# Gate products of the RG-LRU block: one full-precision product, or three products of rounded parts

## The chip, the cores and the metric

The kernel runs on the 8 cores of one Trainium2 chip. Each core takes 64 of the 512 prompt tokens (with everything before them, where the recurrence needs it) and one of the 8 sample sequences, 72 rows of its own in all, and reads all weights from memory by itself. The metric is the device time of the slowest core in microseconds. The engines of a core work side by side and wait for each other by semaphores: the matmul engine (TensorE, PE in the profile; PEld is its weight load), VectorE (DVE), ScalarE (ACT), SyncE (SP, which here only issues transfers) and GpSimd (POOL, hardly used).

## The reference, cut to what matters

One decoder layer: a combined input projection, sliding-window attention beside a recurrent branch, an output projection and an MLP. The change touches the gates of the recurrent branch:

```python
xc, conv_new = causal_conv(xr, conv_prev, conv_w[l], conv_b[l])      # four taps, per channel

def rg_lru(x, pos, h0, w_a, b_a, w_x, b_x, lam):
    xb = xf.reshape(B, T, N_LRU_BLOCKS, LRU_BLOCK)                     # 8 blocks of 128 channels
    gate_a = jax.nn.sigmoid(jnp.einsum('btnc,ncd->btnd', xb, w_a) + b_a)
    gate_x = jax.nn.sigmoid(jnp.einsum('btnc,ncd->btnd', xb, w_x) + b_x)
    log_a = -LRU_C * gate_a * jax.nn.softplus(-lam)
    a = jnp.exp(log_a)
    mult = jnp.sqrt(-jnp.expm1(2.0 * log_a))
    bterm = xf * gate_x * mult                                        # uses xc itself too
    h = lax.associative_scan(combine, (a, bterm))                     # h_t = a_t * h_(t-1) + bterm_t
```

## The kernel before, in words

**Weights in slabs.** All large weights come as 171 further slabs and one first slab of 128 x 2048 float32 (1 MB each), in the order in which they are used. SP loads them into a ring of places; a load waits until PE has used the slab that held the place (slab_used), or, for places that are free only later, for another event (`slab_load`, line 410). The ring begins with 9 places and ends with 18. Each slab is split: ACT writes w_hi, the slab rounded to float32r (`high`, line 813), into one of 3 buffers; DVE writes w_lo, the slab less w_hi, in place of the slab (`low`, line 1061). ACT's next write into a w_hi buffer waits for PE and for DVE. PE then forms three products for one: w_hi with the upper and the lower part of the activations, and w_lo with the upper part (lines 531 and 560). The small products of the attention and the gates are in float32 with no split (line 637).

**Order of the work.** Every engine's instructions stand in an order written out by hand. The input projection alternates: one slab of the recurrent input branch ("xr", 8 of them, one for each block n of 128 channels), then slabs of k and v, q, or the gate branch. Behind each xr slab runs a loop for its block:

- DVE: `branch_out(n)` scales xr into xp; ACT: `tap0(n)`, first tap of the convolution, into xc; DVE: `taps(n)`, the three further taps, each of 539 columns, each waiting for the one before.
- PE: `gates(n)`, two gates x two halves of 270 and 269 columns, from conv_ready on. It stands inside the products of the next xr slab for n = 0 and 1, behind the third slab after the xr slab for n = 2, and behind the second for n = 3 to 7 (GATES_AFTER, line 84).
- ACT: `gate_tanhs(n)`: orders the gate weights of block n + 2, then two tanh's of the gates, an exponential and a further tanh; later `tau_root(n)`.
- DVE: `decay(n)` and `states(n)`, the recurrence itself, which write t_a, t_x and the state. They stand ahead of `branch_out(n + 1)` and `taps(n + 1)`, with w_lo's between them.

On DVE block n therefore runs: decay(n - 1), a w_lo, states(n - 1), branch_out(n), taps(n), and the w_lo's of the next slabs. (In block 1 one more w_lo stands between branch_out and taps.) After block 7 come the output projection, first its 8 slabs of the attention (needs no recurrence), then its 8 slabs of the recurrent branch (needs states(7)), then the MLP with 64 and 64 slabs. In that part the order on DVE and ACT is given by the slab: evacuation of a finished bank, then the w_lo three slabs ahead, then lesser work.

Of the kernel before, what the change touches and what calls it, by code (L numbers as in the profile page):

```python
# [17 lines left out]
F32 = mybir.dt.float32  # L18
F32R = mybir.dt.float32r
ALU = mybir.AluOpType  # L20
ACT = mybir.ActivationFunctionType
# [3 lines left out]
P = 128  # L25
# [11 lines left out]
NB = LRU_W // P  # L37
CONV_W = 4
# [8 lines left out]
T = TP + DEC_T  # L47
# [17 lines left out]
LT = CONV_IN - HIST  # L65
LH = (LT + 1) // 2
# [135 lines left out]
def hymba_core(nc, weights, x_t, x_own, params, consts, rel_bias, onehot, gy_mask, key_mask, w_gates, cache_kt,  # L202
# [11 lines left out]
    def sb(name, shape, dt, offset):  # L214
        return nc.alloc_sbuf_tensor_at(name, [P] + shape, dt, offset=offset)

    def small(name, shape, dt=F32):
        return sb(name, shape, dt, region(4 * int(np.prod(shape))))
# [43 lines left out]
    LB = (CONV_IN * 4 + 31) // 32 * 32  # L262
# [6 lines left out]
    reg_r = region(R_BYTES + REC_BYTES + ATT_BYTES)  # L269
    reg_l, reg_t = reg_r + R_BYTES, reg_r + R_BYTES + REC_BYTES  # L270
    rb = sb("rb", [T], F32, reg_r)
    gate_w = sb("gate_w", [2, 2, P], F32, reg_r + 4 * T)
    assert 4 * (T + 4 * P) <= R_BYTES
    assert REC_BYTES + ATT_BYTES >= X_BYTES
    x_raw = sb("x_raw", [KT, T], F32, reg_l)
    xp = sb("xp", [CONV_IN], F32, reg_l)
    xc = sb("xc", [LT], F32, reg_l + LB)
    t_a = sb("t_a", [LT], F32, reg_l + 2 * LB)
    t_x = sb("t_x", [LT], F32, reg_l + 3 * LB)
    t_e = sb("t_e", [LT], F32, reg_l + 4 * LB)  # L280
    hs = xp[:, HIST:CONV_IN]
    spread = sb("spread", [T], F32, reg_l + LB)

    att = part(reg_t, reg_t + ATT_BYTES)
# [25 lines left out]
    par = small("par", [NPAR])  # L310
# [4 lines left out]
    sp2 = small("sp2", [NB])  # L315
    spm = small("spm", [NB])
    half_b = small("half_b", [2, NB])
    r_tm = small("r_tm", [4, N_CHUNK])
    conv_out = small("conv_out", [NB, 2, HIST])
    lru_out = small("lru_out", [NB, 2])  # L320
# [26 lines left out]
    ps = ctx.enter_context(nc.psum_tensor("ps", [P, 8, BANK], F32))  # L347

    def sem(name):
        return ctx.enter_context(nc.semaphore(name))  # L350
# [4 lines left out]
    gate_landed = [sem(f"gate_landed{i}") for i in range(2)]  # L355
# [10 lines left out]
    sp_exp, sp_ready = sem("sp_exp"), sem("sp_ready")  # L366
    gy_summed, gy_ready = sem("gy_summed"), sem("gy_ready")
    xp_ready, tap0_ready, conv_ready, gates_ready = sem("xp_ready"), sem("tap0_ready"), sem("conv_ready"), sem("gates_ready")
    tanh_a, tanh_x, tau_ready, tau_forced, root_tau, a_ready = sem("tanh_a"), sem("tanh_x"), sem("tau_ready"), sem("tau_forced"), sem("root_tau"), sem("a_ready")
    hs_ready = sem("hs_ready")  # L370
    tm_out, res_out = sem("tm_out"), sem("res_out")
# [13 lines left out]
    def col(name, i=0, n=1):  # L385
        a = COL[name][0]
        return par[:, a + i:a + i + n]
# [99 lines left out]
    def _(pe):  # L487
# [125 lines left out]

        def gates(n):
            pe.wait_ge(conv_ready, n + 1)
            pe.wait_ge(gate_landed[n % 2], 16 * (n // 2 + 1))
            if n == 0:

                pe.wait_ge(rb_ready, 1)
                pe.wait_ge(gy_ready, 1)  # L620
            else:
                pe.wait_ge(tanh_x, n)

            if n == 1:
                pe.wait_ge(kt_ready, 1)
            if n == 2:
                pe.wait_ge(q_ready, 1)
            if n == 3:
                pe.wait_ge(scores_read, 1)
            if n == 4:  # L630
                pe.wait_ge(pt_ready, 1)
            if n == 5:
                pe.wait_ge(o_ready, 1)
            for gi in range(2):
                for c in range(2):
                    w = min(LH, LT - c * LH)
                    ins = nc.tensor.matmul(ps[:, 2 + 2 * gi + c, 0:w], gate_w[:, n % 2, gi, :], xc[:, c * LH:c * LH + w],  # L637
                                           start=True, stop=True)
            ins.then_inc(gates_ready, 1)

        def input_sums():
# [109 lines left out]
        for n in range(NB):  # L751
# [4 lines left out]
            first = X_SLAB[n] + (1 if n else 2)  # L756
# [53 lines left out]
    def _(act):  # L810
# [57 lines left out]
        def tap0(n):  # L868
            act.wait_ge(xp_ready, n + 1)
            A(xc[:, :], xp[:, 0:LT], ACT.Identity, bias=col("conv_b", n), scale=col("conv_w", n)).then_inc(tap0_ready, 1)  # L870

        def gate_tanhs(n):
            act.wait_ge(gates_ready, n + 1)
            if n + 2 < NB:

                act.dma_start(gate_w[:, n % 2, :, :], w_gates[:, n + 2, :, :]).then_inc(gate_landed[n % 2], 16)
            if n:

                act.wait_ge(hs_ready, n)
            else:  # L880
                act.wait_ge(sp_ready, 1)
            for dst, b, gi, done in ((t_a, 2, 0, tanh_a), (t_x, 4, 1, tanh_x)):
                for c in range(2):
                    w = min(LH, LT - c * LH)
                    ins = A(dst[:, c * LH:c * LH + w], ps[:, b + c, 0:w], ACT.Tanh, bias=half_b[:, gi, n:n + 1], scale=0.5)  # L885
                ins.then_inc(done, 1)
            act.wait_ge(tanh_a, n + 1)
            A(t_e[:, :], t_a[:, :], ACT.Exp, bias=spm[:, n:n + 1], scale=spm[:, n:n + 1]).then_inc(a_ready, 1)
            A(t_a[:, :], t_a[:, :], ACT.Tanh, bias=sp2[:, n:n + 1], scale=sp2[:, n:n + 1]).then_inc(tau_ready, 1)

        def tau_root(n):
            act.wait_ge(tau_forced, n + 1)
# [70 lines left out]
        A(rb[:, 0:PREV0], ps[:, 2, 0:PREV0], ACT.Copy)  # L963
        A(rb[:, PREV0:T], ps[:, 3, 0:T - PREV0], ACT.Copy).then_inc(rb_ready, 1)
        tap0(0)
        for n in range(1, NB):
            ahead = slabs_ahead(n)
            gate_tanhs(n - 1)
            if n >= 6:
                gelu_tanh(n - 6)  # L970
            high(ahead.pop(0))
            tau_root(n - 1)
            if n == 1:
                high(ahead.pop(0))
                high(ahead.pop(0))
            if n == 6:
                mix_high(0)
            if n == 3:
                q_copy(1)
            tap0(n)  # L980
            if n == 1:
                keys_copy()
            if n == 2:
                q_copy(0)
            if n == 4:
                probs_copy()
            for s in ahead:
                high(s)
            if n == 5:
                o_copy()  # L990
            if n == 6:
                mix_square(0)
            if n == 3:
                exps()
            for g in range(G_Q, G_ATT):
                if X_SLAB[n] < last_slab(g) < X_SLAB[n + 1]:
                    tm_evacuate(g)
# [59 lines left out]
    def _(dve):  # L1057
# [108 lines left out]
        def taps(n):  # L1166
            dve.wait_ge(tap0_ready, n + 1)
            for j in range(1, CONV_W):
                ins = v.scalar_tensor_tensor(xc[:, :], xp[:, j:j + LT], col("conv_w", n + j * NB), xc[:, :], ALU.mult, ALU.add)  # L1169
                if j < CONV_W - 1:  # L1170
                    step(ins)
            ins.then_inc(conv_ready, 1)
            v.tensor_copy(conv_out[:, n, 0, :], xp[:, TP:TP + HIST])
            step(v.tensor_copy(conv_out[:, n, 1, :], xp[:, CONV_IN - HIST:CONV_IN]))

# [88 lines left out]
            v.tensor_tensor(m_lo[:, :, :], gained_f[:, :, :], m_hi[:, :, :].bitcast(F32), ALU.subtract).then_inc(mix_lo_ready, 1)  # L1264


        branch_out(0)
        dve.wait_ge(gy_summed, 1)
        v.tensor_tensor(gy[0:HEADS, :], ps[0:HEADS, 5, BANK - GY:BANK], gym[0:HEADS, :], ALU.add).then_inc(gy_ready, 1)
# [254 lines left out]
```

## Time and profile before

| | us |
|---|---|
| median of 3 runs | 645.21 (643.37 to 645.47) |
| the profiled execution | 644.65 |
| its slowest core (core 1), span | 642.7 |
| the other cores' spans | 637.2 to 641.0 |
| PE busy | 610.1 (95%) |
| PEld busy | 414.2 (64%) |
| DVE busy | 522.4 (81%) |
| ACT busy | 441.4 (69%) |
| memory traffic | 189.74 MB, mean 295 GB/s |

The span is the time from the first to the last instruction of one core; the device time has a little more around it. A busy share over the whole span is a mean over parts that are bound by different things, so the rows below are read by stretch. In the rows "us" is how long a group of instructions took, and instructions on one engine overlap by some hundredths: the start of the next tells what one costs in a row. What stands in brackets is how long the engine was idle before and which instruction ended that. PE's matmuls are pipelined; there too the distance between starts counts.

### The profile page before, as it was taken

Reading aid. Unit: us, or ns where it says so; the run is one execution under the profiler, and the core shown is the slowest. Engines: PE = TensorE matmul, PEld = TensorE weight load, DVE = VectorE, ACT = ScalarE, POOL = GpSimd, SP = SyncE. Lnnn points to the kernel's source line nnn. Section 1 sums busy time; section 2 is a strip of 40 time slices with the busy share of each in tenths; the row PEclk is TensorE's granted clock in tenths of the full one; section 3 lists DMA queues with packets and bytes.
Section 4 is the critical chain, followed back from the end, with each engine's and each line's share of the span. In section 5 each row is a group of like instructions: output and inputs, shape, how many; then the busy total and the mean of one; then the engine's idle time right before and its main releaser. Section 6 shows DMA issues by size and latency. Waiting matters only on the chain.

```text
span 642.7 us, 7714 instructions; the slowest of 8 cores (637.2 to 642.7 us)
## 1 busy us (share of the span) xinstructions
PE 610.1 (95%) x3053; PEld 414.2 (64%) x3053; DVE 522.4 (81%) x511; ACT 441.4 (69%) x375; POOL 0.2 (0%) x4
## 2 busy tenths in 40 slices
PE   2979989999999989999999999999999999999994
PEld 2858776988798745666666666666666666554562
DVE  4786579796868899989898988889888887777873
ACT  3874666686668776787777777777677666656661
POOL 0000000000000000000000000000000000000000
PEclk9979999999999999999999999999999999999898
DMA  8998759655379979799999999999999999999981
GB/s 220 303 333 263 253 122 342 218 178 205 131 270 305 341 273 321 277 331 339 321 348 342 333 344 329 342 347 347 326 344 338 343 342 340 338 329 344 348 306 37
DMA packets 30149, 189.74 MB, mean 295 GB/s; under 512 B 3705, under 2 KB 6497, under 8 KB 8153
## 3 DMA queue, kind: packets, MB, share of 16 engines
q1 hardware_dynamic: 29166, 188.22, 87.1%
q10 hardware_dynamic: 948, 1.04, 0.6%
q8 instruction: 24, 0.39, 0.2%
q14 instruction: 11, 0.09, 0.1%
HBM read 187.69 MB, written 1.80 MB: 295 GB/s over the span
## 4 chain that ended last, share of the span: by engine, by line
PE 76%; DMA 9%; DVE 8%; ACT 3%; SPq 2%; issue 1%; ACTq 0%; DVEq 0%
PE ps L560 60%; PE ps L531 11%; DMA w_raw<-weights 9%; DVE w_lo L1066 4%; PE ps L637 2%; ACT w_hi L820 1%; PE ps L674 1%; SPq L431 1%; DVE xp L1195 1%; PE ps L768 1%; SPq L442 0%; ACT L885 0%; DVE xc L1169 0%; SPq L437 0%; DVE h L1344 0%
## 5 line engine op out<-in xcount | busy, mean ns | idle before, releaser
L1066 DVE TENSOR_TENSOR w_lo<-w_raw,w_hi 128x2048 fp32r<-128x2048 f32 x171 | 390.3, 2289 | 65.7 <-ACT w_hi L820 64.9
L820 ACT ACTIVATE w_hi<-w_raw 128x2048 fp32r<-128x2048 f32 x171 | 325.6, 1914 | 99.6 <-PE ps L560 45.2
L560 PE MATMUL ps<-w_hi,hid_hi 128*72 128x512 f32 x256 | 101.0, 395 | 1.1 <-ACT w_hi L820 1.1
L560 PE MATMUL ps<-w_hi,u_hi 128*72 128x512 f32 x256 | 101.3, 396 | 0.0
L560 PE MATMUL ps<-w_hi,hid_lo 128*72 128x512 f32 x256 | 101.3, 396 | 0.0
L560 PE MATMUL ps<-w_hi,u_lo 128*72 128x512 f32 x256 | 100.2, 392 | 0.0
L560 PE MATMUL ps<-w_lo,hid_hi 128*72 128x512 f32 x256 | 70.5, 397 | 0.7 <-DVE w_lo L1066 0.6
L560 PE MATMUL ps<-w_lo,u_hi 128*72 128x512 f32 x256 | 69.5, 393 | 0.0
L560 PEld LDWEIGHTS ps<-w_hi,hid_hi 128*72 128x72 f32 x256 | 36.2, 141 | 25.9 <-issue 3.7
L560 PEld LDWEIGHTS ps<-w_lo,hid_hi 128*72 128x72 f32 x256 | 35.6, 142 | 26.5 <-DVE w_lo L1066 5.3
L560 PEld LDWEIGHTS ps<-w_hi,hid_lo 128*72 128x72 f32 x256 | 36.3, 142 | 22.9 <-issue 0.4
L560 PEld LDWEIGHTS ps<-w_lo,u_hi 128*72 128x72 f32 x256 | 36.2, 141 | 22.9
L560 PEld LDWEIGHTS ps<-w_hi,u_hi 128*72 128x72 f32 x256 | 36.2, 141 | 21.4
L560 PEld LDWEIGHTS ps<-w_hi,u_lo 128*72 128x72 f32 x256 | 36.1, 141 | 21.4
L531 PE MATMUL ps<-x_hi,w_hi 128*128 128x268 f32 x224 | 47.0, 291 | 0.0
L531 PE MATMUL ps<-x_lo,w_hi 128*128 128x268 f32 x224 | 45.9, 286 | 0.0
L560 PE MATMUL ps<-w_hi,x_hi 128*72 128x512 f32 (+1 forms) x88 | 37.1, 421 | 4.1 <-ACT w_hi L820 4.1
L560 PE MATMUL ps<-w_hi,x_lo 128*72 128x512 f32 (+1 forms) x88 | 36.2, 412 | 0.0
L531 PEld LDWEIGHTS ps<-x_hi,w_hi 128*128 128x128 f32 x224 | 35.4, 188 | 1.2 <-issue 0.4
L531 PEld LDWEIGHTS ps<-x_lo,w_hi 128*128 128x128 f32 x224 | 34.9, 188 | 0.0
L531 PE MATMUL ps<-x_hi,w_lo 128*128 128x268 f32 x224 | 29.7, 287 | 0.0
L531 PEld LDWEIGHTS ps<-x_hi,w_lo 128*128 128x128 f32 x224 | 28.5, 188 | 0.1
(221 smaller groups left out, 567.3 us busy)
## 6 DMA issues: line engine op xcount, KB each, us to landing
w_raw<-weights SPq DMA_DIRECT2D x171, 1024.0 KB, 17.4
x_raw<-x_t SPq DMA_DIRECT2D x8, 536.0 KB, 13.5
w_raw<-weights SPq DMA_DIRECT2D x2, 512.0 KB, 10.9
gate_w<-w_gates ACTq DMA_DIRECT2D x6, 128.0 KB, 5.2
h<-x_own SPq DMA_DIRECT2D x1, 576.0 KB
gy_dram<-gy SPq DMA_DIRECT2D x1, 512.0 KB
bias_p<-gy_dram SPq DMA_DIRECT2D x8, 48.0 KB
y<-h SPq DMA_DIRECT2D x1, 324.0 KB
```

What stands on the lines that cost most here:

```text
L431: sp.dma_start(x_raw[:, XG * i:XG * (i + 1), :], x_t[:, XG * i:XG * (i + 1), :]).then_inc(x_landed[i], 16)
L531: ins = nc.tensor.matmul(ps[:, half, 0:HALF], w[:, k * P:(k + 1) * P], x[:, k, half * HALF:(half + 1) * HALF], start=k == 0 and x is x_hi ...
L560: ins = nc.tensor.matmul(ps[0:t1 - t0, bank, :], x[:, k0 + j, t0:t1], w[:, j * CB:(j + 1) * CB], start=first and j == 0 and w is wh and x ...
L637: ins = nc.tensor.matmul(ps[:, 2 + 2 * gi + c, 0:w], gate_w[:, n % 2, gi, :], xc[:, c * LH:c * LH + w], start=True, stop=True)
L674: ins = nc.tensor.transpose(ps[:, bank, j * OWN:(j + 1) * OWN], src[0:OWN, j * P:(j + 1) * P], ident[0:OWN, 0:OWN])
L768: ins = nc.tensor.matmul(ps[0:OWN, GAIN_BANKS[j], :], ones[0:1, 0:OWN], gain[0:1, j * CB:(j + 1) * CB], start=True, stop=True)
L820: A(w_hi[s % HI_RING][:, :], w_raw[PLACE[s]][:, :], ACT.Copy).then_inc(hi_ready, 1)
L1066: v.tensor_tensor(w_lo[p][:, :], w_raw[p][:, :], w_hi[s % HI_RING][:, :].bitcast(F32), ALU.subtract).then_inc(lo_ready, 1)
L1195: step(v.tensor_tensor_scan(hs[:, :], t_e[:, :], t_x[:, :], 0.0, ALU.mult, ALU.add))
```

## The change

Both operands of the gate products are split as the large weights are. ACT writes gate_hi, the block's gate weights (2 x 128 columns) rounded to float32r; DVE writes gate_lo, the remainder, over the gate weights. The last tap of the convolution is computed twice: once rounded into xc_hi, once in full into xc, which later steps need; xc_lo is their difference. xc_hi and xc_lo lie where t_a and t_x will be written after the products. Each product is then three: gate_hi with xc_hi, gate_hi with xc_lo, gate_lo with xc_hi, summed in the same bank. Both halves are 270 columns wide, so one column of padding is set to zero at the start. PE waits for gate_lo_ready in place of the landing of the gate weights. ACT makes gate_hi of block n + 1 behind the tanh's of block n.

```diff
+    gate_lo = sb("gate_lo", [2, 2, P], F32R, reg_r + 4 * T)
...
+    xc_hi = sb("xc_hi", [2 * LH], F32R, reg_l + 2 * LB)
+    xc_lo = sb("xc_lo", [2 * LH], F32R, reg_l + 3 * LB)
...
+    gate_hi = small("gate_hi", [2, P], F32R)
...
         def gates(n):
             pe.wait_ge(conv_ready, n + 1)
-            pe.wait_ge(gate_landed[n % 2], 16 * (n // 2 + 1))
+            pe.wait_ge(gate_lo_ready, n + 1)
...
             for gi in range(2):
                 for c in range(2):
-                    w = min(LH, LT - c * LH)
-                    ins = nc.tensor.matmul(ps[:, 2 + 2 * gi + c, 0:w], gate_w[:, n % 2, gi, :], xc[:, c * LH:c * LH + w],
-                                           start=True, stop=True)
+                    first = True
+                    for gw, x in ((gate_hi[:, gi, :], xc_hi), (gate_hi[:, gi, :], xc_lo), (gate_lo[:, n % 2, gi, :], xc_hi)):
+                        ins = nc.tensor.matmul(ps[:, 2 + 2 * gi + c, 0:LH], gw, x[:, c * LH:(c + 1) * LH],
+                                               start=first, stop=not first and x is xc_hi)
+                        first = False
...
+        def gate_high(n):
+
+            act.wait_ge(gate_landed[n % 2], 16 * (n // 2 + 1))
+            A(gate_hi[:, :, :], gate_w[:, n % 2, :, :], ACT.Copy).then_inc(gate_hi_ready, 1)
...
             A(t_a[:, :], t_a[:, :], ACT.Tanh, bias=sp2[:, n:n + 1], scale=sp2[:, n:n + 1]).then_inc(tau_ready, 1)
+            if n + 1 < NB:
+                gate_high(n + 1)
...
         tap0(0)
+        gate_high(0)
...
         def taps(n):
             dve.wait_ge(tap0_ready, n + 1)
             for j in range(1, CONV_W):
-                ins = v.scalar_tensor_tensor(xc[:, :], xp[:, j:j + LT], col("conv_w", n + j * NB), xc[:, :], ALU.mult, ALU.add)
-                if j < CONV_W - 1:
-                    step(ins)
-            ins.then_inc(conv_ready, 1)
+                if j == CONV_W - 1:
+                    v.scalar_tensor_tensor(xc_hi[:, 0:LT], xp[:, j:j + LT], col("conv_w", n + j * NB), xc[:, :], ALU.mult, ALU.add)
+                step(v.scalar_tensor_tensor(xc[:, :], xp[:, j:j + LT], col("conv_w", n + j * NB), xc[:, :], ALU.mult, ALU.add))
+            v.tensor_tensor(xc_lo[:, 0:LT], xc[:, :], xc_hi[:, 0:LT].bitcast(F32), ALU.subtract).then_inc(conv_ready, 1)
+            dve.wait_ge(gate_hi_ready, n + 1)
+            v.tensor_tensor(gate_lo[:, n % 2, :, :], gate_w[:, n % 2, :, :], gate_hi[:, :, :].bitcast(F32), ALU.subtract)\
+                .then_inc(gate_lo_ready, 1)
             v.tensor_copy(conv_out[:, n, 0, :], xp[:, TP:TP + HIST])
...
+        for x in (xc_hi, xc_lo):
+            v.tensor_scalar(x[:, LT:2 * LH], par[:, 0:2 * LH - LT], 0.0, None, ALU.mult)
         branch_out(0)
```

How the order of the instructions changes is shown at two places. First DVE at block 2, from the end of `branch_out(2)` over the taps to the w_lo's behind them, before:

```order
L1163 TENSOR_TENSOR xp<-ps,rb 128x8
L1169 SCALAR_TENSOR_TENSOR xc<-xp,par,xc 128x539 x3
L1173 COPY conv_out<-xp 128x3
L1174 COPY conv_out<-xp 128x3
L1066 TENSOR_TENSOR w_lo_114<-w_raw_96,w_hi_63 128x2048
```

and after the change:

```order
L1180 TENSOR_TENSOR xp<-ps,rb 128x8
L1188 SCALAR_TENSOR_TENSOR xc<-xp,par,xc 128x539 x2
L1187 SCALAR_TENSOR_TENSOR xc_hi<-xp,par,xc 128x539
L1188 SCALAR_TENSOR_TENSOR xc<-xp,par,xc 128x539
L1189 TENSOR_TENSOR xc_lo<-xc,xc_hi 128x539
L1191 TENSOR_TENSOR gate_lo<-gate_w,gate_hi 128x256
L1193 COPY conv_out<-xp 128x3
L1194 COPY conv_out<-xp 128x3
L1083 TENSOR_TENSOR w_lo_117<-w_raw_99,w_hi_63 128x2048
```

Three operations stand between the taps and the first w_lo that were not there; nothing else has changed places. Second, ACT from the tanh's of block 0 on (t_a, t_x and t_e are the gates' and the decay's buffers), before:

```order
L888 ACTIVATE t_e<-t_a,spm 128x539
L889 ACTIVATE t_a<-t_a,sp_133 128x539
L820 ACTIVATE w_hi_64<-w_raw_100 128x2048
L893 ACT_TABLE_LOAD
L893 ACTIVATE t_a<-t_a 128x539
```

and after:

```order
L902 ACTIVATE t_e<-t_a,spm 128x539
L903 ACTIVATE t_a<-t_a,sp_136 128x539
L884 ACTIVATE gate_hi<-gate_w 128x256
L829 ACTIVATE w_hi_64<-w_raw_103 128x2048
L909 ACT_TABLE_LOAD
L909 ACTIVATE t_a<-t_a 128x539
```

The copy of the next block's gate weights stands ahead of the w_hi. On PE the 4 products of a block become 12 in the same place.

## Rows read from the trace of the kernel before

**Rows 1.** Busy time by stretch, core 1: PE, PEld, DVE, ACT, POOL, PE clock, DMA share.
```profile
108.00:224.00 116.00, 115.69 (x758) 97.87 (x759) 92.19 (x166) 82.59 (x106) 0.00 (x0) 1.00 0.69 239
224.00:262.00 38.00, 34.23 (x157) 20.52 (x156) 36.80 (x38) 26.90 (x23) 0.00 (x0) 0.96 0.90 311
260.00:270.00 10.00, 10.00 (x49) 6.00 (x48) 9.97 (x9) 7.77 (x9) 0.00 (x0) 1.00 0.57 225
270.00:280.00 10.00, 10.00 (x45) 6.16 (x44) 8.41 (x12) 7.09 (x6) 0.00 (x0) 1.00 0.99 336
```

**Rows 2.** PE in order of time: start, us, line, operation, [idle before <- releaser].
```profile
237.88 1.42 PE L560 MATMUL ps<-w_lo,o_hi 128*72 128x512 f32 x4 [3.14 <-DVE w_lo L1066]
```

**Rows 3.** The chain of waits that ended last: start us, us, what.
```profile
88.01 1.84 PE ps L637 x8
...
108.31 1.16 PE ps L560 x4
109.47 1.82 PE ps L637 x8
...
135.37 11.85 PE ps L531 x96
...
154.21 1.82 PE ps L637 x8
...
196.45 1.82 PE ps L637 x8
...
216.68 1.82 PE ps L637 x8
...
257.16 5.55 PE ps L560 x24
...
550.87 33.54 DMA w_raw<-weights
```

**Rows 4.** DVE in order of time, around the taps.
```profile
84.25 2.40 DVE L1169 SCALAR_TENSOR_TENSOR xc<-xp,par,xc 128x539 f32<-128x539 f32 x3
...
103.37 2.41 DVE L1169 SCALAR_TENSOR_TENSOR xc<-xp,par,xc 128x539 f32<-128x539 f32 x3 [0.99 <-ACT xc L870]
...
149.23 2.41 DVE L1169 SCALAR_TENSOR_TENSOR xc<-xp,par,xc 128x539 f32<-128x539 f32 x3 [0.99 <-ACT xc L870]
...
193.03 2.41 DVE L1169 SCALAR_TENSOR_TENSOR xc<-xp,par,xc 128x539 f32<-128x539 f32 x3 [0.98 <-ACT xc L870]
...
202.73 0.17 DVE L1181 TENSOR_TENSOR t_a<-t_a,par 128x8 f32<-128x8 f32 x1 [0.74 <-ACT t_a L889]
...
210.22 0.44 DVE L1159 TENSOR_TENSOR xp<-ps,rb 128x268 f32<-128x268 f32 x1 [0.23 <-PE ps L531]
...
212.12 2.41 DVE L1169 SCALAR_TENSOR_TENSOR xc<-xp,par,xc 128x539 f32<-128x539 f32 x3 [0.99 <-ACT xc L870]
...
229.10 2.29 DVE L1066 TENSOR_TENSOR w_lo<-w_raw,w_hi 128x2048 fp32r<-128x2048 f32 x1 [0.29 <-ACT w_hi L820]
```

**Rows 5.** DVE in order of time, operations of the new ones' kinds.
```profile
21.43 0.77 DVE L1106 SCALAR_TENSOR_TENSOR x_lo<-x_raw,par,x_hi 128x536 fp32r<-128x536 f32 x1
22.12 1.22 DVE L1116 TENSOR_TENSOR w_lo<-w_raw,w_hi 128x1024 fp32r<-128x1024 f32 x1
...
237.74 0.75 DVE L1264 TENSOR_TENSOR rec_lo<-rec_f,rec_hi 128x576 fp32r<-128x576 f32 x1
238.41 0.74 DVE L1344 SCALAR_TENSOR_TENSOR h<-ps,nrm,h 72x512 f32<-72x512 f32 x1
...
255.53 0.45 DVE L1357 TENSOR_TENSOR u_lo<-u_f,u_hi 128x288 fp32r<-128x288 f32 x1
255.90 0.74 DVE L1344 SCALAR_TENSOR_TENSOR h<-ps,nrm,h 72x512 f32<-72x512 f32 x1
```

**Rows 6.** ACT in order of time, a rounded copy.
```profile
253.45 0.45 ACT L1029 ACTIVATE u_hi<-u_f 128x288 fp32r<-128x288 f32 x1 [0.31 <-DVE u_f L1351]
```

**Rows 7.** Busy time by stretch, as in Rows 1, behind PE's stand.
```profile
240.00:242.00 2.00, 2.00 (x6) 1.13 (x5) 2.00 (x2) 2.00 (x2) 0.00 (x0) 0.50 1.06 344
```

More of the change, by code:

```diff
@@ L281, in hymba_core @@
     hs = xp[:, HIST:CONV_IN]
+    xc_hi = sb("xc_hi", [2 * LH], F32R, reg_l + 2 * LB)
+    xc_lo = sb("xc_lo", [2 * LH], F32R, reg_l + 3 * LB)
+    assert 2 * LH * 4 <= LB
     spread = sb("spread", [T], F32, reg_l + LB)
@@ L368, in hymba_core @@
     xp_ready, tap0_ready, conv_ready, gates_ready = sem("xp_ready"), sem("tap0_ready"), sem("conv_ready"), sem("gates_ready")
+    gate_hi_ready, gate_lo_ready = sem("gate_hi_ready"), sem("gate_lo_ready")
     tanh_a, tanh_x, tau_ready, tau_forced, root_tau, a_ready = sem("tanh_a"), sem("tanh_x"), sem("tau_ready"), sem("tau_forced"), sem("root_tau"), sem("a_ready")
```

## The prediction

> **What bounds the kernel now.** I read the busy times by stretch first, then the chain of waits, then VectorE's (DVE's) instructions in order of time around each block of the recurrence, and the DMA share last.
>
> The program falls into three parts. From 108 to 224 us the matmul engine (PE) is busy 115.69 of 116.00 us and DVE 92.19 [rows 1]: PE sets the pace there. From 224 to 262 us DVE is busy 36.80 of 38.00 us [rows 1]: it works off its queue, and PE even stands 3.14 us for a w_lo [rows 2]. The DMA share is 0.57 in 260 to 270 us and 0.99 in 270 to 280 [rows 1], and the end of the chain goes back through one transfer of 33.54 us [rows 3], many times what one slab needs: the queue of weight transfers has work from about 266 us on, and its start there hangs on PE freeing a ring place. So PE, DVE or the transfers: whatever arrives late at 257 to 266 us stays late to the end, and what happens before counts by the lateness that it leaves there.
>
> Before 108 us the chain runs round a loop: gate product, ScalarE (ACT), DVE, PE. At 108.31 us PE takes up a w_lo the moment DVE has it [rows 3]; DVE wrote it straight behind the taps that began at 103.37 [rows 4].
>
> **The change part by part.**
>
> *Gate products.* A block's product takes 88.01 to 89.85 us and 1.82 us at 109.47, in 8 records for 4 instructions, 0.228 us each [rows 3]. The new form is 12 products of 270 columns, each operand rounded. The nearest row is the 128x268 product of the input branch, 96 in 11.85 us, 0.1234 each [rows 3]; it too has a load of 128 columns for each product. 12 x 0.1243 (0.1234 x 270/268) = 1.49 us, a saving of 0.34 us a block. The other end is that a product costs what a record of today's costs: 12 x 0.228 = 2.73, that is 0.90 dearer. I take 1.49, since form, width and rounding are those of the row. The Trainium skill ("FP8 and Floating Point Precision", TensorE Precision Notes) says that true FP32 goes four times through the array; three passes for four would be 1.82 x 3/4 = 1.37 us, a saving of 0.45 us a block by that page where the row gives 0.34. The row has the overhead of each product in it.
>
> *DVE, each block.* One more tap of 539 elements into xc_hi: rounded operations of 536 elements start 0.69 us apart (21.43, 22.12) [rows 5]. xc_lo, a subtraction of 539: the one of 576 leads the next by 0.67 (237.74, 238.41), less 37 elements, 0.63. gate_lo, 256 elements: 288 take 0.37 (255.53, 255.90), so 0.34 [rows 5]. The last tap now must be waited for: +0.04, as taps that wait follow each other at 0.79 (three in 2.40) [rows 4]. Sum 1.70 us a block, 8 x 1.70 = 13.6. With the full durations of these rows and no overlap (0.77 + 0.75 + 0.45) it is 1.97; the lower end is 1.5, should the rounded tap and the small subtraction overlap more. All of it stands ahead of what PE waits for: gate_lo is last, so the product of a block can start 1.70 us later after its taps than now. Behind it on DVE queue the next w_lo's, which PE waits for. Two one-column operations at the start (about 0.1 us each) lie beside the wait for the bias product and cost nothing.
>
> *ACT, each block.* gate_hi, a copy of 256: a rounded copy of 288 takes 0.45 us [rows 6], of which a tenth overlaps with the next as on DVE: about 0.32 for 256. It stands ahead of a w_hi that DVE often waits for. Its own wait, for gate weights ordered a block earlier, is long over. Without that cover it would hold ACT, with tanh results and all w_hi behind it.
>
> *Where this shows.* I carry the lateness of each engine from block to block (8 blocks, 0 to 7), "margin" being gate product start, less taps start, less 2.41 us.
> - Blocks 0 and 1: a saving of 0.34 in block 0 goes to the copy on ACT. In block 1 the margin is 88.01 - 84.25 - 2.41 = 1.35 [rows 3, 4], under 1.70: PE waits 0.35 and then has the 0.34 back. Lateness at the taps of block 2: +0.1.
> - Block 2: taps and the w_lo behind them are on the chain. +1.70 in full: 1.80 at 108.31. PE then is the chain, and the product gives back 0.34: 1.46.
> - Block 3 has a margin of 3.1 (this and block 5's by the same subtraction on their rows of the two views, the 8 blocks have 8 pairs of rows, of which those of blocks 1, 4, 6 and 7 are shown); the softmax shift behind the taps holds PE by 0.05. After the product 1.17.
> - Block 4: DVE had 1.57 + 1.70, less 0.6 of idle time, so starts the taps 2.68 late; margin 154.21 - 149.23 - 2.41 = 2.57 [rows 3, 4]; the product waits until 2.68 + 1.70 - 2.57 = 1.81 late, 1.84 with the semaphore, then 1.50.
> - Block 5 has a margin of 3.8 and DVE idles nearly 3 us before it; only the saving counts: 1.16.
> - Block 6: taps 1.16 + 0.32 = 1.48 late; margin 196.45 - 193.03 - 2.41 = 1.01; PE starts the product 1.48 + 1.70 - 1.01 = 2.17, with the semaphore 2.20 late, then 1.86. DVE goes on 3.18 late.
> - Block 7: DVE has 0.74 us of idle time at 202.73 and 0.23 at 210.22 [rows 4] to give; with 0.15 added by the late w_hi it starts the taps of 212.12 at 2.36 late and leaves them at 2.36 + 1.70 = 4.06. PE's own lateness is 1.6.
>
> From there DVE is the chain. It has 0.29 us of idle time in one piece (229.10) [rows 4] until 248 us, and that is behind ACT, which is as late, the state of block 7 and the last operand of the output product come from it, and PE at 257.16 [rows 3] is 4.06 late. No taps stand behind block 7, so nothing is added after it. The ring place that restarts the transfers at 266 us is freed 4.06 late, and 114 slabs at the transfers' own rate follow.
>
> Sum: 644.65 us is the profiled execution's time (core 1, span 642.7 and 1.95 around it); 644.65 + 4.1 = 648.75. The median of the runs shown is 645.21, 0.56 above that execution; on it the sum is 649.3. I say 649.0. With 1.5 and 1.97 us a block, which enter about four times, the ends are 4.06 - 0.8 = 3.3 and 4.06 + 1.1 = 5.2: 647.9 to 650.4.
>
> **The rivals.**
> - *The saving on PE decides, and the kernel gets faster.* One mechanism: DVE, busy 92.19 of 116.00 us [rows 1], has 23.8 us of idle time for the 13.6, so PE's stretch shrinks by 0.34 a block, 8 x 0.34 = 2.7: 642.5. For it: PE's 99.7% there. Against it: the taps of block 2 are on the chain at 108.31, and DVE's idle time lies before the taps of blocks 3 to 5, not after those of block 7. It decides only if DVE reaches 218 us less than 0.3 late.
> - *Only PE's lateness reaches the end.* If DVE's queue of w_lo runs so far ahead of PE's use that 2.5 us of DVE lateness are taken up in 224 to 262 us, PE's 1.6 is left: 646.8 on the median. For it: PE's busy share there is only a tenth below full. Against it: the 3.14 us in which PE stands are spent waiting for DVE [rows 2].
> - *The longer stand costs clock.* PE reaches the w_lo of 237.88 us 2.5 us less late than DVE, so it stands 5.6 us instead of 3.14 [rows 2]. Behind today's stand the granted clock is 0.50 in 240 to 242 us [rows 7], the lower level, 1.2 GHz. A product of 512 columns takes 5.55/24 = 0.231 us at the full clock [rows 3], so about 0.2 more at half. If the low clock covers one slab more, 12 products, PE loses 2.4 us; what DVE's being the later of the two takes up lies between all and nothing: 649 to 651.5, say 650.5. Against it: no row shows a longer low clock after a longer stand. The Trainium skill ("TensorE: Matmul & The Clock Gate", HAM oscillation — how this bites in real kernels) has every burst behind a long wait start cold; by that rule the low clock comes once here as it does now, and its length after the restart, not the wait's, is what costs: no more than the 4.06.
> - *A rounded product costs what a record of today's does*, 0.228 us. Then each product is 1.24 dearer than forecast, three times on the loop of blocks 0 to 2 (3.7), and PE's gains of blocks 3 to 7 turn into losses: 649.3 + 3.7 = 653 at least. Against it: 0.1234 [rows 3].
>
> That the change would not do what it says is out: the order shows all 12 products and the new operations in place.
>
> **How the numbers follow.** Forecast 0.58 (its own range 647.9 to 650.4); the saving decides 0.07; only PE's lateness 0.17; clock 0.12; dear products 0.06. A measurement of this kernel tells about 0.3% from no change, 643.3 to 647.1 us. Faster is the first rival, 0.07. No change is most of the second, 0.16. Slower is the rest, 0.77. The range leaves out the faster case and the dear products and takes in most of the others: 646.2 to 652.0.
>
> **What would show it.** Right: 12 gate products in about 1.5 us; 1.7 us more of DVE from the first tap to conv_out; w_lo behind the taps of block 2 about 1.8 later against 108.31; the product of block 6 waiting for gate_lo; PE standing over 5 us where it stood 3.14; the slab transfers starting again near 270 us instead of 266, and the same spacing after it. Wrong in the ledger: a lateness at 257 us other than 4.1. Wrong in the frame: the lateness there shrinking or growing by the end, so that the transfers are not what carries it.

## The result, and the profile after

The changed kernel takes 652.32 us (651.37 to 661.89, 4 runs) against 645.10 (643.37 to 645.47) for the kernel before on the same chip. The ratio is 1.0112, 95% interval 1.0085 to 1.0139: 7.2 us slower (5.5 to 9.0 by the interval), where about 4 (649.0) was forecast, and 0.3 us above the range of 646.2 to 652.0. (One of the four runs, the 661.89, was disturbed, with a lower clock on two cores, and is not in the ratio.) The profiled execution took 651.78 us; its slowest core is core 3 with a span of 650.0, and the mean span of the eight cores went from 639.8 to 646.1.

| | before (core 1) | after (core 3) |
|---|---|---|
| PE busy | 610.1 (95%) | 612.0 (94%) |
| DVE busy | 522.4 (81%) | 536.2 (82%) |
| ACT busy | 441.4 (69%) | 443.8 (68%) |
| memory traffic | 189.74 MB | 189.77 MB |

DVE has 13.8 us more work, 1.73 a block. First the stretches of [rows 1] in the changed kernel, core 3, and four short ones. Columns as there; the number behind POOL is the granted clock of PE.

```profile
108.00:224.00 116.00, 114.04 (x770) 97.21 (x769) 94.75 (x172) 77.66 (x106) 0.00 (x0) 0.98 0.65 222
224.00:262.00 38.00, 32.52 (x148) 18.97 (x146) 36.73 (x42) 27.42 (x25) 0.00 (x0) 0.96 0.86 293
260.00:270.00 10.00, 9.94 (x49) 5.88 (x48) 9.94 (x10) 8.05 (x10) 0.00 (x0) 1.00 0.82 302
104.00:106.00 2.00, 0.00 (x0) 0.00 (x0) 2.00 (x1) 1.17 (x1) 0.00 (x0) 1.00 0.94 328
106.00:108.00 2.00, 1.75 (x4) 1.12 (x5) 2.00 (x2) 1.69 (x1) 0.00 (x0) 0.50 1.18 352
108.00:110.00 2.00, 2.00 (x12) 1.97 (x11) 2.00 (x2) 0.22 (x1) 0.00 (x0) 0.65 0.93 311
174.00:176.00 2.00, 2.00 (x7) 1.16 (x7) 1.97 (x5) 0.78 (x3) 0.00 (x0) 0.57 0.84 307
176.00:178.00 2.00, 2.00 (x7) 1.16 (x6) 2.00 (x2) 0.00 (x0) 0.00 (x0) 0.58 0.46 147
```

The clock of 108 to 224 us is 0.98 where it was 1.00. The short stretches show why: at 106 us and again at 174 us PE runs at 0.50, the lower of its two levels, 1.2 GHz. Then the chain of waits, in order of time (start, us, what), against [rows 3]:

```profile
103.90 2.31 DVE w_lo L1083
106.25 1.98 PE ps L567 x4
108.23 2.10 PE ps L645 x12
...
174.03 4.49 PE ps L567 x12
178.52 1.52 PE ps L645 x12
```

The four w_lo products of slab 13, 1.16 us at 108.31 before, take 1.98, and the gate product of block 2 behind them 2.10 where 1.49 was forecast. The block 5 product at 178.52, at full clock, takes 1.52. What the clock did follows on what PE did. PE in order of time, the idle time before in brackets:

```profile
101.62 0.46 PE L567 MATMUL ps<-w_hi,x_hi 128*72 128x512 f32 x1 [0.68 <-ACT w_hi L829]
...
106.25 1.98 PE L567 MATMUL ps<-w_lo,x_hi 128*72 128x512 f32 x4 [2.55 <-DVE w_lo L1083]
...
198.62 0.36 PE L645 MATMUL ps<-xc_hi,gate_hi 128*128 128x270 f32 x1 [1.18 <-DVE xc_lo L1189]
...
241.99 1.54 PE L567 MATMUL ps<-w_lo,o_hi 128*72 128x512 f32 x4 [3.31 <-DVE w_lo L1083]
```

At 106.25 PE had stood (sat idle) 2.55 us for the w_lo that DVE writes behind the taps. In the kernel before it stood 0.78 us there, in the same core 3:

```profile
103.45 1.14 PE L560 MATMUL ps<-w_lo,x_hi 128*72 128x512 f32 x4 [0.78 <-DVE w_lo L1066]
```

The line at 198.62 is the product of block 6: PE waits there for the last of DVE's preparation, gate_lo; the view puts the wait down to xc_lo, the one just before it. The line at 241.99 is the stand of [rows 2]: 3.31 us where over 5 was forecast. DVE around the taps of block 2, against 103.37 in [rows 4]:

```profile
99.52 1.59 DVE L1188 SCALAR_TENSOR_TENSOR xc<-xp,par,xc 128x539 f32<-128x539 f32 x2 [0.99 <-ACT xc L879]
101.16 0.78 DVE L1187 SCALAR_TENSOR_TENSOR xc_hi<-xp,par,xc 128x539 fp32r<-128x539 f32 x1
101.85 0.78 DVE L1188 SCALAR_TENSOR_TENSOR xc<-xp,par,xc 128x539 f32<-128x539 f32 x1
102.66 0.72 DVE L1189 TENSOR_TENSOR xc_lo<-xc,xc_hi 128x539 fp32r<-128x539 f32 x1
103.30 0.42 DVE L1191 TENSOR_TENSOR gate_lo<-gate_w,gate_hi 128x256 fp32r<-128x256 f32 x1
103.64 0.16 DVE L1193 COPY conv_out<-xp 128x3 f32<-128x3 f32 x1
```

From the first tap to conv_out it is 4.12 us. The kernel before, core 3, block 3:

```profile
123.14 2.41 DVE L1169 SCALAR_TENSOR_TENSOR xc<-xp,par,xc 128x539 f32<-128x539 f32 x3 [0.99 <-ACT xc L870]
125.46 0.16 DVE L1173 COPY conv_out<-xp 128x3 f32<-128x3 f32 x1
```

That is 2.32 us. In the mean of the eight blocks of core 3 the change adds 1.79 us a block, by starts, where the prediction had 1.70.

**The end.** Slab 57's transfer, the one that starts the unbroken row of transfers, is issued at 270.00 us in core 3 where it was 261.02:

```profile
270.00 3.11 SPq L433 DMA_DIRECT2D w_raw<-weights  x2
```

A meter for what follows: in each core, the start of this transfer less the start of block 0's gate product, and of that the difference to the same core before. I call it the lateness at the restart. It does not contain where a core begins. It is 8.23 us in the mean of the eight cores, and it is the same to 0.03 us in each core at the first instruction of decay(7) on DVE, which stands right behind the last taps (8.23): nothing is added or given back between them. The forecast was 4.06. Core 3 itself is 8.64 us late.

### The profile page after: what moved, and what is told of

Same layout as the page of the kernel before. It is cut to its first block, busy times and chain, and to the rows that moved or that the text cites. A ratio compares the mean times of both kernels' runs of the same rounds, so it can differ in the third digit from the quotient of the medians.

```text
span 650.0 us, 7811 instructions; the slowest of 8 cores (643.7 to 650.0 us)
## 1 busy us (share of the span) xinstructions
PE 612.0 (94%) x3085; PEld 415.1 (64%) x3085; DVE 536.2 (82%) x537; ACT 443.8 (68%) x383; POOL 0.2 (0%) x4
## 2 busy tenths in 40 slices
DMA packets 30151, 189.77 MB, mean 292 GB/s; under 512 B 3705, under 2 KB 6497, under 8 KB 8153
## 4 chain that ended last, share of the span: by engine, by line
PE 63%; DVE 15%; DMA 12%; ACT 7%; issue 2%; SPq 0%; ACTq 0%; DVEq 0%
PE ps L567 51%; DMA w_raw<-weights 10%; DVE w_lo L1083 7%; PE ps L538 5%; ACT w_hi L829 3%; PE ps L509 2%; DVE xc L1188 2%; DMA x_raw<-x_t 2%; PE ps L645 1%; DVE xp L1215 1%; PE ps L582 1%; PE ps L683 1%; ACT L899 1%; PE ps L777 1%; DVE xc_hi L1187 1%
## 5 line engine op out<-in xcount | busy, mean ns | idle before, releaser
L567 PE MATMUL ps<-w_hi,x_hi 128*72 128x512 f32 (+1 forms) x88 | 35.7, 405 | 0.7 <-ACT w_hi L829 0.7
L567 PE MATMUL ps<-w_lo,x_hi 128*72 128x512 f32 (+1 forms) x88 | 24.8, 410 | 4.5 <-DVE w_lo L1083 4.5
## 6 DMA issues: line engine op xcount, KB each, us to landing
x_raw<-x_t SPq DMA_DIRECT2D x8, 536.0 KB, 13.8
```

The source lines that it names most:

```text
L567: ins = nc.tensor.matmul(ps[0:t1 - t0, bank, :], x[:, k0 + j, t0:t1], w[:, j * CB:(j + 1) * CB], start=first and j == 0 and w is wh and x ...
```

## The experiments

In what follows, the ledger is the prediction's list of how late each engine is from block to block. **Theory A:** a good part of the miss is the low clock, and its cause is PE's stand before it. **Theory B:** DVE's extra work is what counts, through every block that passes it on, and the clock only fills time in which PE would have stood anyway. All runs are in one table; the times are ratios to the kernel before on the same chip. "Low" counts the stretches at 0.50 between 60 and 220 us in the eight cores together. "Late" is the lateness at the restart, mean of the cores; "late, none low" its mean over the cores without such a stretch (core 0 left out, which has one in the kernel before too, at 169 us).

| kernel | ratio | low | late | late, none low |
|---|---|---|---|---|
| changed, first run | 1.0112 [1.0085, 1.0139] | 16 | 8.23 | - |
| changed, second run | 1.0106 [1.0076, 1.0137] | 16 | 7.92 | - |
| stands filled | 1.0092 [1.0059, 1.0126] | 3 | 6.02 | 5.6 |
| stands filled, again | 1.0094 [1.0062, 1.0127] | 3 | 6.03 | 5.6 |
| stands and attention filled | 1.0108 [1.0085, 1.0131] | 0 | 6.21 | 6.4 |
| products alone | 0.9965 [0.9939, 0.9990] | 1 | -2.04 | -2.0 |
| preparation alone | 1.0171 [1.0137, 1.0204] | 15 | 9.73 | - |
| filled, ACT's copy moved | 1.0089 [1.0062, 1.0117] | 3 | 5.09 | 4.7 |
| weight splitting hidden | 1.0046 [1.0023, 1.0068] | 4 | 3.12 | 2.6 |
| new form in blocks 3 to 7 | 1.0031 [1.0011, 1.0051] | 1 | 3.48 | 3.5 |
| before, slab 35 filled | 1.0014 [0.9986, 1.0041] | 1 | 0.01 | 0.0 |
| new form in blocks 0, 3, 5 | 1.0005 [0.9987, 1.0024] | 1 | -0.83 | -0.8 |
| the two together | 1.0009 [0.9983, 1.0034] | 3 | -0.46 | -0.9 |

**The changed kernel once more**, beside others on one chip:

> The changed kernel as it is, beside the filled one on one chip (the runs so far were on chips whose times for the kernel before differ, 645.1 and 642.1). Ratio to the kernel before 1.011 (1.0085 to 1.014), and in each core two stretches at a granted clock of 0.50 before 224 us: near 106 us in all, the other near 80 or near 174 us.

651.35 us (650.04 to 653.39). The ratio came as expected. All eight cores have the stretch at 106 to 109 us again; six have one near 80 us and two have one near 176; among them core 7 has all three, and core 0 has only the one near 107.

**PE kept busy in its stands.** 7 products in the stand of slab 9 and 9 in that of slab 13, whose result nobody reads, so that PE does not sit idle there.

```diff
+        def keep_busy(times, xp):
+            pe.wait_ge(xp_ready, xp)
+            for _ in range(times):
+                nc.tensor.matmul(ps[0:OWN, 0, :], x_hi[:, 0, OWN0:T], x_hi[:, 0, 0:CB], start=True, stop=True)
...
+                    if s in FILL:                     # FILL = {9: (7, 2), 13: (9, 3)}
+                        keep_busy(*FILL[s])
                     pe.wait_ge(lo_ready, s + 1)
```

> The changed kernel, with products of 128x72 by 128x512 whose result nobody reads, on TensorE between the w_hi part and the w_lo part of slab 9 (7 of them) and of slab 13 (9), where TensorE of the changed kernel stands 1.98 and 2.55 us for VectorE. Nothing else differs. Theory A (the granted clock, 0.50 for 3.4 us at 106 us in all eight cores, is what carries some 1.7 of the miss, and its cause is the stand before it): no clock of 0.50 between 78 and 111 us in any core, the w_lo part of slab 13 takes 1.15 us instead of 1.98 and the gate product of block 2 1.5 instead of 2.1; lateness against the kernel before at the root of block 3 some 4 us instead of 5.7; time 650.5 (the 3.4 us at 174 us may stay), 649.5 if the second stretch goes too. Theory B (VectorE's 1.8 us per block are what counts, the clock only fills time in which TensorE would have stood for VectorE anyway): the stretch goes but the time stays 652.0 to 652.5.

> The kernel with unread products in the stands of slabs 9 and 13 again, to be compared with the changed kernel on one chip. Theory A: 1.6 us less by the stretch at 106 us, and 1.6 more in the cores that then have none at 174 us either: 2 to 3 us under the changed kernel (ratio to the kernel before 1.007 to 1.008). Theory B: no difference.

No core has a low stretch near 80 or 106 us in either run. PE in order of time, core 3, the added products in the second line:

```profile
103.12 0.39 PE L576 MATMUL ps<-w_hi,x_lo 128*72 128x512 f32 x1
103.35 2.20 PE L560 MATMUL ps<-x_hi 128*72 128x512 f32 x9
106.06 1.15 PE L576 MATMUL ps<-w_lo,x_hi 128*72 128x512 f32 x4 [0.51 <-DVE w_lo L1092]
```

The w_lo products start where they did (each core's own start aside) and take 1.15 us instead of 1.98, and the transfer of slab 57 in this core is issued at 266.75 instead of 270.00:

```profile
106.00:108.00 2.00, 1.94 (x12) 1.63 (x13) 2.00 (x2) 1.88 (x1) 0.00 (x0) 1.00 0.74 253
...
266.75 6.24 SPq L434 DMA_DIRECT2D w_raw<-weights  x3
```

The lateness at the restart comes in steps: in both runs 5.6 us in the cores with no low stretch and 7.2 in those with one near 174. The changed kernel has 8.7 with those of 106 and 174, 7.9 to 8.0 with those of 80 and 106, and 9.5 in the one core with all three (core 0 is lower by 1.6 throughout, as its own kernel before has a stretch at 169 us). So the stretch at 106 costs 1.5 us, that at 174 1.6, that at 80 0.8, and none of it is taken up before the restart: theory A holds for the trace, 1.9 us in the mean of the cores.

The device times alone, which are those of the slowest core, do not settle it: 650.58 (648.92 to 652.65) against 651.35 on one chip, 0.8 us, less than the 2 to 3 expected. The spans of all cores do: over the six runs of each kernel on that chip the mean span of the eight cores is 646.8 us changed and 645.3 filled, 1.5 us less, give or take 0.5 (95%). Three cores of eight still have the stretch at 174.

**And in the attention of block 5.** Four more such products among the small ones, one behind each of the first two pairs, two in the middle of the last four. (There are eight small products, in 16 records; the expectation miscounts them.)

> As the run before, and four more unread products among the twelve small products of the attention at 170 to 174 us (two behind the first four, two in the middle of the last four), some 1 us of added work on TensorE. Theory A: no clock of 0.50 between 78 and 178 us in any core; the gate product of block 5 starts some 0.7 us earlier than in the changed kernel beyond what slab 13 gives (1.7 less for the clock, 1.0 more for the added work); time 649 to 650. Theory B: 653, by the added 1 us.

No low stretch in any core between 60 and 236 us, and every core but core 0 is 6.35 to 6.47 us late. That is 0.8 more than the cores of the run before that had none, and 0.8 less than those that had one. The added work costs what it weighs, and it pays only where the stretch would have come: three cores of eight there. The time did not fall. So B's sum (653, by the added work) is wrong by its place in the trace, though the time agrees with it within the interval, and A's time (649 to 650) was not reached: 1.0108 on 645.1 is 652.1.

**The products alone, the preparation alone.** In the first the twelve products take parts of x_hi as operands, so its gates are not those of the reference.

```diff
+                    for gw, x in ((12, 13), (12, 14), (15, 13)):
+                        ins = nc.tensor.matmul(ps[:, 2 + 2 * gi + c, 0:LH], x_hi[:, gw, 0:P],
+                                               x_hi[:, x, c * (T - LH):c * (T - LH) + LH], start=first, stop=gw == 15)
```

> The kernel before with only its four float32 gate products replaced by twelve rounded ones on operands that have long been there (parts of x_hi), so no new work on VectorE or ScalarE and no new wait; the gates are then not the reference's. Both theories: the product takes 1.50 instead of 1.82 us, so the saving is 0.33 per block on TensorE. If TensorE sets the end in all 8 blocks the time is 645.1 - 2.6 = 642.5; if VectorE's chain bounds the late blocks, 644. Forecast 643.5. More than 645.5 would say that twelve products are no saving where they stand.

> The changed kernel with its splitting on VectorE and ScalarE and its waits, but with the four float32 products of the kernel before on TensorE (the lower part of the gate weights goes to a buffer of its own and is not read). Both theories: as the changed kernel, and 0.33 us per block later on TensorE where TensorE flows behind: 652.3 to 655, forecast 653.5. Theory A adds that the stretch at 0.50 near 106 us is there in all cores, since the stand for w_lo of slab 13 does not depend on the form of the product. If the time were near 645, the twelve products and not the preparation would be the cause.

The first is faster, 0.9965, and its gate product starts get earlier by 0.30 to 0.33 us in each block: 0.31, against 0.34 of the forecast. Core 3:

```profile
169.21 1.69 PE L638 MATMUL ps<-x_hi 128*128 128x270 f32 x12
170.73 0.41 PE L531 MATMUL ps<-x_hi,w_hi 128*128 128x268 f32 x2
```

1.52 us from start to start. The second is the slowest of all, 1.0171: that is 656.1 on 645.1, above the 652.3 to 655 expected. It is 9.7 us late at the restart, 1.5 to 1.8 more than the changed kernel; in the cores that have the same two low stretches, near 106 and 174, it is 10.5 against 8.7. That is what the cheaper product is worth there (8 x 0.31 = 2.5 at most, since behind a wait less of it shows). The stretch near 106 us is in six of its eight cores behind the same stand of 2.55 us, not in all as theory A had it. This is also the cleanest view of the clock's price: the two cores with a stretch at 174 alone are 8.8 us late, the two with 106 and 174 are 10.5, with the same instructions and the same stand.

**The splitting of the gate weights hidden.**

```diff
+            if n in NEW:                              # all 8 blocks
+                dve.wait_ge(gate_hi_ready, NEW.index(n) + 1)
+                v.tensor_tensor(gate_lo[:, n % 2, :, :], gate_w[:, n % 2, :, :], gate_hi[:, :, :].bitcast(F32), ALU.subtract)
             dve.wait_ge(tap0_ready, n + 1)
...
             tau_root(n - 1)
+            gate_high(n)                              # was behind the tanh's of gate_tanhs(n - 1)
```

> The changed kernel, with the splitting of the gate weights put where its engines are idle: ScalarE makes gate_hi between the square root of a block and the first tap of the next, VectorE makes gate_lo before it waits for that first tap. What is left ahead of the product is the second last tap and xc_lo: 1.4 us instead of 1.8 of VectorE, and nothing of ScalarE. From the filled kernel's 5.5 us of lateness at the last taps: the 0.4 enters four times (blocks 1 or 2, 4, 6, 7) and ScalarE's 0.25 some three times, so 5.5 - 1.6 - 0.75 = 3.2. Theory A: TensorE stands 2.0 instead of 2.55 us at slab 13; if the low clock comes back there 4.8 us, if not 3.2: 648.3 to 650. Theory B: 7.2 - 2.35 = 4.9: 650.

**Only ACT's copy moved**, on top of the filled kernel:

> The filled kernel (unread products in the stands of slabs 9 and 13), with ScalarE's copy gate_hi moved behind the square root of a block, where ScalarE waits for VectorE; everything of VectorE as in the changed kernel. It tells how much of the lateness that is left without low clock (5.6 us at the last taps, from each core's own first gate product, in the cores that have no stretch at 0.50) is ScalarE's copy: in the filled kernel each block's copy puts VectorE 0.25 later from decay to states. If it enters in blocks 1, 2 and 7 (the ones where VectorE's start of the taps decides) 5.6 - 0.75 = 4.85; if it is taken up by idle time, 5.6.

The copy costs 0.90 us in all (5.6 to 4.7; 0.75 expected). The further step to the hidden form takes gate_lo off DVE's way, 0.34 us a block, and the first tap starts 0.08 us sooner behind the branch, 0.42 in all; it brings 2.1 us (4.7 to 2.6 in the cores with none low). Followed by block in core 3, DVE at conv_out gains 0.4 to 0.5 us in each of blocks 2, 3, 4, 6 and 7, and nothing in block 5, whose product has room enough (3.8 us by the prediction), nor in block 1, where making gate_lo ahead of the tap delays the tap instead. With block 1, whose product also waits for DVE (0.53 us), DVE's added time enters in six blocks. The ledger carries it through the same six; only its range counted "about four". With a ratio of 1.0046 the hidden form is the better form of the change, and still slower than the kernel before. Its stand at slab 13 is 2.12 to 2.15 us, and four of eight cores fall to the low clock behind it, each 1.5 us later than the rest. One that does and one that doesn't, cores 4 and 0, stretch 106 to 108 us:

```profile
106.00:108.00 2.00, 2.00 (x11) 1.91 (x11) 2.00 (x2) 0.00 (x0) 0.00 (x0) 0.59 1.02 274
106.00:108.00 2.00, 2.00 (x13) 1.69 (x14) 2.00 (x2) 1.90 (x1) 0.00 (x0) 1.00 1.08 426
```

**The new form from block 3 on.**

> The new form in blocks 3 to 7 only, blocks 0 to 2 as in the kernel before. By the filled kernel's own steps from one block to the next (first taps of block 6 to the last of block 7: 2.93 to 5.74, that is 2.8; blocks 3 to 5 work off what they add) the lateness at the last taps is 2.9 instead of 8.9 us: 648.0. Theory A: no stretch at 0.50 near 80 or 106 us, as in the kernel before; one near 174 us may come. If blocks 0 to 2 cost only their share by count the time would be 645.1 + 7.2 x 5/8 = 649.6.

1.0031, or 647.1 on 645.1, and 3.5 us late (2.9 expected). Five of eight blocks cost less than half of the lateness; blocks 0 to 2 with what they trigger cost the rest, 8.2 less 3.5. This kernel shows a wait the ledger had as 0.05 by itself, since nothing is late before block 3. PE's waits in core 3 (us in total, times, longest):

```profile
PE ps L654 <- DVE xc_lo L1202: 1.6, 2, 1.2
PE ps L654 <- DVE probs_s L1250: 0.4, 1, 0.4
```

The longest wait for DVE's preparation is that of block 6, 1.2. probs_s is the last read of the softmax shift, which stands on DVE behind the taps of block 3; the gate product needs its banks. In the changed kernel it is 0.4 too.

**The kernel before, filled at slab 35; the new form where DVE has time.**

```diff
+                    if s == S_REC - 1:                # 11 unread products into bank 4
+                        keep_busy_late(11)
```

> The kernel before, with 11 unread products (128x72 by 128x512, into a bank nobody uses then) in TensorE's stand of 3.14 us at slab 35, ahead of the one stretch at 0.50 that all cores have before the transfers restart. If that stretch costs as the one at slab 13 did in the changed kernel (1.6 us), and VectorE follows TensorE behind it: no stretch near 233 to 242 us and 643.6. If VectorE's row of work bounds that part, as its 36.8 of 38 us suggest, the stretch goes and the time stays within 0.5 us of 645.1. Forecast 644.6.

The low stretch behind [rows 2] is gone in all eight cores, and the restart moves by -0.01 to 0.04 us in the six cores in which nothing else differs. (Core 0 lost its stretch at 169 us and is 1.56 earlier, core 3 got one and is 1.59 later: the price of that stretch once more.) Core 3 of the kernel before, then of the filled one (waits of PE between 224 and 262 us):

```profile
PE ps L560 <- DVE w_lo L1066: 3.1, 1, 3.1
PE ps L674 <- DVE h L1344: 0.5, 1, 0.5
```

```profile
PE ps L682 <- DVE h L1352: 1.4, 1, 1.4
PE ps L568 <- DVE w_lo L1074: 0.6, 1, 0.6
```

What the clock gives back PE stands for DVE a little later, 1.4 instead of 0.5 us. Here theory B is right: behind slab 35, where DVE sets the pace, the low clock costs nothing, and in the input projection, where PE is the later of the two, it costs 0.8 to 1.6 us a stretch.

> The new form only in blocks 0, 3 and 5, where VectorE has the time behind the taps, with gate_hi and gate_lo made in idle time (ScalarE between root and first tap, VectorE ahead of its wait for that tap); the other blocks as before. By the kernel with the products alone (-0.31 per block, no step of it lost by the last taps) the lateness is -0.93 in all cores, and with 1.4 us more in VectorE's block 3 the product there still waits no more than 0.1 for the softmax shift. 644.2 to 644.5, ratio 0.9985 to 0.999: below what five rounds can tell from no change; the trace's starts of the gate products decide.

> The run before with the 11 unread products of the other in the stand at slab 35: the two gains add, 0.9 and whatever the filling of the kernel before shows (0 to 1.6): 642.6 to 644.3.

Both came out at no change that can be measured. At the restart the first is 0.83 us earlier than the kernel before, of 0.93 forecast, the second 0.87 in the cores without a stretch near 170 us, of which it has three. So the 642.6 to 644.3 us expected of the second did not come. No version tried that computes the reference's gates beats the kernel before by a measurable amount.

## Why the prediction was wrong, point by point

- **Direction and main mechanism: right.** DVE's preparation stands ahead of what PE waits for, and is more than the product saves. The frame holds too: DVE paces 224 to 262 us, and the lateness at the last taps reaches the restart in full. And it reaches the end: the mean span of the eight cores, over the runs that are in each ratio, is longer than that of the kernel before by 7.4 us for a lateness of 7.9 (changed, second run), 9.8 for 9.7 (preparation alone), 6.5 for 6.2, 5.5 and 5.9 for 6.0 (the filled ones), 4.3 for 5.1, 3.0 for 3.1, 3.1 for 3.5, -0.6 for -0.8 and -2.6 for -2.0, each to 0.4 to 1.2 us either way. A single profiled execution scatters more: its mean end was 3.4 and 5.4 us late for 6.0, 7.0 for 8.2.
- **The product: right.** 12 products of 0.1243, 1.49 us; measured 1.51 from start to start where PE flows, and 0.31 of saving for 0.34. Where PE had waited, the first product takes longer and it is 1.59 (block 1 at 83.97, next work at 85.56). Four blocks wait, 0.3 us. Three of the four passes that the Trainium skill ("FP8 and Floating Point Precision", TensorE Precision Notes) gives true FP32 would have been 1.37, an estimate; against the measured 1.51 the row was the better guide.
- **DVE's term: 1.79 for 1.70**, six times 0.09: 0.5 us. The ledger itself passes it on in six blocks; the count of four was used for the range alone. With six the upper end is 4.06 + 6 x 0.27 = 5.7 us, 650.9 and not 650.4, still under what was measured.
- **ACT's copy: the size was right** (0.31 from start to start for 0.32), the place was not. The ledger let block 0's copy fall into the block's saving, gave block 1's no place, and had it in blocks 6 and 7 alone, 0.47. It costs 0.90, by the run in which it alone was moved: 0.4 us.
- **The softmax shift behind the taps of block 3: 0.37 for 0.05**, 0.3 us. It is 0.4 as well in the kernel with the new form from block 3 on, where nothing is late before, so the ledger had the room there too large.
- These four make 1.5 us and lead from 4.06 to 5.6, the lateness of the cores with no low stretch. ACT's part was taken out by a run of its own; the other three are worked out from rows. None is wrong in kind.
- **The step that failed: the clock.** At block 2 the ledger charges "+1.70 in full" on DVE's side and gives back 0.34 for a product at full clock. That PE stands longer by what DVE is late was carried in time but not in clock: the term for it before 224 us is nothing, with no reason given. PE's 0.78 us of waiting for w_lo became 2.55, 1.8 more, and behind it PE ran at 0.50 in all eight cores; in core 3 that is +0.8 on the w_lo products and +0.6 on the gate product. That and the second stretch (near 80 or 174 us) make 2.6 of the 4.2 us by which the lateness was missed. The prediction had the mechanism as a rival ("the longer stand costs clock", 0.12) but looked for it at 237.88 alone. There it would not have mattered, as the filled kernel before shows, and the stand did not grow either: 3.31 us, with 1.19 and 0.32 more in two waits ahead of it, since PE was itself 6.3 us late at the last gate product and not 1.6.
- By the Trainium skill ("TensorE: Matmul & The Clock Gate", HAM oscillation — how this bites in real kernels) a burst behind a long wait starts cold, where the waits of its example are some 3 to 5 us. The traces agree at slab 13 for a shorter one, 2.55 us, in 22 of 24 cores. The prediction put the rule to the longest wait only; the wait that mattered was one that the change lengthened.
- "Only PE's lateness reaches the end" is out: PE comes to the last gate product 6.3 us late in the mean of the cores, DVE leaves the taps of that block 8.2 late, and 8.2 is what arrives. "The saving decides" is out, and so are the dear products.
- The list of what would show it: 1.5 us, 1.7 us (1.79) and block 6's wait (1.18 us) came; w_lo behind the taps of block 2 starts 2.5 later in place of 1.8 (core 3, less the 0.3 by which this core begins later); over 5 us of stand did not come; the restart is at 270.00 as said, in a core in which it was 261.02 and not 266: that match is luck.

What stays open: why the second stretch comes near 80 us in one core and near 174 in another. Near 80 us it follows PE's stand at slab 9, 1.75 us before and 1.95 to 2.01 after, which is the same in the cores that have the stretch and those that have none. At 174 PE had not stood at all but done eight small products of 256 and 32 columns; the kernel before has the same stretch in one core of eight. No run tells what decides it. For the filled kernels the gain shows in the mean span of the cores; in the device time of the slowest core it was not resolved.

## What to carry to other kernels

Work added on one engine can be charged twice where the matmul engine waits for it: by its time, and by the clock that the matmul engine may lose behind the longer wait. So go through every wait that a change lengthens and not only the longest one. Count how often an added cost enters a loop over blocks by following it through each block, and use that count for the range. Ask which engine sets the pace behind a low stretch: in this kernel it cost 0.8 to 1.6 us where that was the matmul engine and nothing where it was VectorE (one place). Filling a stand with unread products is worth trying in the first case.

## What the runs showed of the hardware

- A stand of 2.55 us of PE, between stretches in which it was busy, was followed by a granted clock of 0.50 in 22 of 24 cores (three runs), one of 2.12 to 2.15 us in 4 of 8, one of 0.76 to 0.79 us in none of 48 (six runs), all at slab 13.
- At slab 9 a stand of 1.95 to 2.01 us was followed by it in 12 of 24 cores (the same three runs), one of 1.72 to 1.77 us in none of 16 (the kernel before and the hidden form).
- The clock also fell with no stand before it, behind eight small products near 170 us, in 1 core of 8 before and 5 of 8 after.
- Nine products of 512 columns that nobody reads, laid into the stand at slab 13, kept the clock there at 1.00 in all cores and cost nothing, as PE still waited 0.51 us behind them (core 3).
- At the restart of the transfers the cores with no low stretch lie close together over both runs of the filled kernel (5.56 to 5.68); the transfers behind it then spread the cores' ends by several us.
